# The mixer of a macaron layer, rebuilt: projection in plain fp32, all tiles first, scores ahead of the convolution, three convolution tiles on VectorE

**Profiler page.** The page is one execution under the profiler, slowest core; times in us unless marked ns, Lnnn a source line. Parts: engine busy times, 40 slices in busy tenths (PEclk is TensorE's granted clock), DMA queues, the critical chain, the costliest instruction groups (busy, mean ns, idle before and its releaser), DMA issues.

```text
span 442.5 us, 6980 instructions; the slowest of 8 cores (439.4 to 442.7 us)
## 1 busy us (share of the span) xinstructions
PE 393.6 (89%) x2218; PEld 314.0 (71%) x2218; DVE 302.1 (68%) x530; ACT 222.6 (50%) x338; POOL 19.3 (4%) x45
## 2 busy tenths in 40 slices
PE   3825999999999999998899799978589999999993
PEld 1614968776877687763689799855468888788872
DVE  2355956777775977676448778885495877968853
ACT  5225643434343434354477377573665566656621
POOL 2000000000000000000051051100000000000000
PEclk9956999999999999999699799989977888888887
DMA  6999999999999999999999624944999999997001
GB/s 195 327 348 338 335 341 347 270 321 348 341 327 324 335 310 330 334 350 322 331 345 335 255 96 118 298 156 142 304 279 293 292 313 319 331 293 192 0 0 47
DMA packets 17029, 120.39 MB, mean 272 GB/s; under 512 B 1889, under 2 KB 2017, under 8 KB 2530
## 3 DMA queue, kind: packets, MB, share of 16 engines
q1 hardware_dynamic: 16994, 119.95, 83.1%
HBM read 119.42 MB, written 0.52 MB: 271 GB/s over the span
## 4 chain that ended last, share of the span: by engine, by line
PE 72%; DVE 9%; issue 6%; ACT 6%; DMA 4%; SPq 1%; DVEq 1%; ACTq 0%
PE pgu L1278 18%; PE py L1329 9%; PE pgu L1276 7%; PE ph L1341 5%; PE pgu L1400 4%; PE pgu L1401 4%; PE pgu L1405 4%; DMA raw<-ada 4%; PE ph L1462 3%; PE py L1306 3%; PE py L1308 3%; PE py L1307 3%; DVE w_lo L717 2%; ACT w_hi L444 1%; PE pgu L1280 1%
## 5 line engine op out<-in xcount | busy, mean ns | idle before, releaser
L717 DVE TENSOR_TENSOR w_lo<-raw,w_hi 128x2048 fp32r<-128x2048 f32 x64 | 145.2, 2284 | 15.2 <-ACT w_hi L444 15.2
L1278 PE MATMUL pgu<-h,w_hi 128*128 128x384 f32 (+1 forms) x464 | 146.2, 382 | 8.3 <-DVE w_lo L723 8.3
L444 ACT ACTIVATE w_hi<-raw 128x2048 fp32r<-128x2048 f32 (+1 forms) x68 | 124.7, 1855 | 0.0
L1276 PE MATMUL pgu<-h,w_lo 128*128 128x192 f32 (+1 forms) x406 | 104.3, 257 | 0.7 <-DVE h L852 0.7
L1278 PEld LDWEIGHTS pgu<-h,w_hi 128*128 128x128 f32 x464 | 87.4, 193 | 13.7 <-issue 13.7
L1276 PEld LDWEIGHTS pgu<-h,w_lo 128*128 128x128 f32 x406 | 79.4, 196 | 1.0 <-issue 1.0
L732 DVE SCALAR_TENSOR_TENSOR raw<-raw,silu_c 128x1024 f32<-128x1024 f32 x36 | 43.5, 1219 | 6.0 <-DMA raw<-ada 6.0
L1329 PE MATMUL py<-raw,hf_buf 128*128 128x512 f32 x88 | 42.3, 605 | 0.0
L1400 PE MATMUL pgu<-w_hi,h 128*128 128x512 f32 x88 | 40.0, 454 | 1.2 <-ACT h L512 1.2
L1401 PE MATMUL pgu<-w_lo,h 128*128 128x512 f32 x88 | 38.5, 438 | 0.0
L524 ACT ACTIVATE gB<-pgu 128x192 f32<-128x192 f32 x22 | 7.3, 331 | 54.5 <-PE pgu L1278 54.5
(11 more groups left out here) (211 smaller groups left out, 481.2 us busy)
## 6 DMA issues: line engine op xcount, KB each, us to landing
raw<-ada SPq DMA_DIRECT2D x36, 1024.0 KB, 12.7
raw<-gu SPq DMA_DIRECT2D x22, 1024.0 KB, 15.2
raw<-dn SPq DMA_DIRECT2D x22, 1024.0 KB, 10.6
raw<-g SPq DMA_DIRECT2D x22, 1024.0 KB, 7.8
raw<-w_in SPq DMA_DIRECT2D x7, 1024.0 KB, 14.5
raw<-w_out SPq DMA_DIRECT2D x4, 1024.0 KB, 13.1
x_own_sb<-x_own SPq DMA_DIRECT2D x1, 512.0 KB, 5.3
y<-x_own_sb SPq DMA_DIRECT2D x2, 256.0 KB, 2.2
```

The source lines that it names most:

```text
L444: act_fn(split_of(b)[0][:, first:end], src[:, first:end], ACT.Copy).then_inc(hi_r, 1)
L717: TTo(lo, raw_at(b)[0], hi.bitcast(F32), ALU.subtract).then_inc(lo_r, 1)
L1276: mm(to, wlo[:, w], h_hi, start=False, stop=False)
L1278: last = mm(at, whi[:, w], h_k, start=k == 0, stop=k == KT - 1)
```

**Old kernel.**

- median of 2 runs: 445.56 us (444.33 to 446.8)
- the profiled execution's own time: 444.42 us
- its span, slowest core (core 6): 442.7 us; the cores have 439.4 to 442.7
- busy on that core: TensorE 393.6, VectorE 302.1, ScalarE 222.6, GpSimd 19.3 us
- moved by DMA: 120.39 MB, 272 GB/s on average

**Task.**

```python
def sublayer(x, i, fn):
    shift, scale, gate = mod[:, 3 * i], mod[:, 3 * i + 1], mod[:, 3 * i + 2]
    h = rms_norm(x, norm_pre[l, i]) * (1.0 + scale) + shift
    return x + RES_WEIGHTS[i] * gate * rms_norm(fn(h), norm_post[l, i])

def token_mixer(h, w_in, conv_w, conv_b, conv_ln_g, conv_ln_b, sinks, w_out):
    z = h @ w_in                                    # 1024 x 1792
    conv_out = conformer_conv(z[..., :o1], z[..., o1:o2], ...)   # GLU, causal depthwise conv of
                                                    # width 31, LayerNorm over 512 channels, swish
    attn_out = swa_sink_attention(z[..., o2:o3], z[..., o3:o4], z[..., o4:], sinks)
    return jnp.concatenate([conv_out, attn_out], axis=-1) @ w_out
```

**Patch.** The names stand for what they did before; what is new:

- The in-projection is plain float32. Its input is `h2` (one float32 copy, no split), written straight from the transposed x by ScalarE and VectorE; its weights are the landed raw blocks, so the 7 "in" blocks are no longer split, and their raw slots are freed by TensorE's use. A tile is 8 matmuls instead of 16, with no low half to copy and add: `gated` and `glu` read the tile in PSUM.
- x is scaled by its inverse norm on VectorE in full width (`own_hat`, 128x1024) and then transposed in TensorE's transpose mode, where a matmul with a diagonal matrix stood.
- The order on TensorE: ten tiles (b and a of the four channel tiles, k, v), 12 taps of channel tile 3, the four q tiles, v's transposes, the scores, ada group 1 (four blocks), the other 19 taps, LayerNorm sums, softmax transposes, gate broadcast, product with v, out-projection of the attention half first and of the convolution half second.
- VectorE convolves channel tiles 0 to 2 (93 taps), TensorE only tile 3 (31 taps); GpSimd's share of the diagonals shrinks with it, and its LayerNorm step moves to VectorE. ScalarE makes the gate's diagonal.
- The order of `STREAM`: the gate's four ada blocks come ahead of all "in" blocks, the first five blocks of the second feed-forward come ahead of six ada blocks. (2, 3) of the out blocks are loaded and used first.
- Ada groups 2 and 3 are multiplied around the last transposition, three blocks of group 3 behind it. The first split of unit 1 of the second feed-forward stands ahead of the residual.
- In the second feed-forward the transposition of the last unit goes between the two halves of the down rows of the unit before it.

```diff
-DIAGS = 24
+DIAGS = 19
...
+CONV_DVE, CONV_PE = (0, 1, 2), (3,)
+OUT_ORDER = (2, 3, 0, 1)
...
-MIX = [("in", 2), *GROUPS[0], *GROUPS[1][:2], ("in", 3), *GROUPS[1][2:], ("in", 4), ("in", 5), ("in", 6), ("out", 0), *GROUPS[2],
-       ("out", 1), ("out", 2), ("out", 3), ("g2", 0, 0), ("g2", 0, 1), *GROUPS[3]]
+MIX = [*GROUPS[0], ("in", 0), ("in", 1), ("in", 2), ("out", 2), ("out", 3), ("in", 3), ("out", 0), ("in", 4), ("in", 5),
+       ("out", 1), ("in", 6), *GROUPS[1], ("g2", 0, 0), ("g2", 0, 1), ("g2", 1, 0), ("g2", 1, 1), ("dn", 1, 0),
+       *GROUPS[2], *GROUPS[3]]
...
-WEIGHTS = [b for b in STREAM if b[0] != "ada" and b[:2] != ("dn", 0)]
+WEIGHTS = [b for b in STREAM if b[0] not in ("ada", "in") and b[:2] != ("dn", 0)]
...
+        h2 = work[:, D + D // 2:3 * D].rearrange("p (k t) -> p k t", k=KT)
+        hat_own = (ybuf, xn, xn)
+        hat_halo = (xn[:, D // 2:D], ybuf[:, 0:D // 2])
...
+            def h2_part(j, at, src):
+
+                return act_fn(h2[:, j, at], src, ACT.Identity, bias=modcol[:, 3, j:j + 1], scale=amul[:, 1, j:j + 1])
+
+            def mixer_input():
+
+                a.wait_ge(mods_r, mods_at(4))
+                for jj in (0, 2):
+                    a.wait_ge(to_mm, jj + 1)
+                    for i in range(2):
+                        last = h2_part(2 * jj + i, slice(HALO, T), own_bank(jj)[:, i * OWN:(i + 1) * OWN])
+                    last.then_inc(h2a_r, 1)
+                a.wait_ge(th_mm, 1)
+                for j in range(4):
+                    last = h2_part(j, slice(0, HALO), halo_bank(0)[:, j * HALO:(j + 1) * HALO])
+                last.then_inc(h2a_r, 1)
...
+            gated(0)
+            split_hi(("out", 3))
+            tap_diags(0, 6)
+            gated(1)
+            split_hi(("out", 0))
+            mixer_gate_diag()
+            gated(2)
+            split_hi(("out", 1))
+            tap_diags(6, 12)
+            gated(3)
+            tap_diags(12, DIAGS)
+            for ti in range(GLU, GLU + 3):
+                evict(ti)
...
+            exps(0)
+            group_rows(1)
+            a.wait_ge(tap_mm, PE_TAPS)
+            for n, ct in enumerate(CONV_PE):
+                last = act_fn(cacc[:, ct, :], ph[:, P * n:P * (n + 1)], ACT.Identity, bias=convb_col[:, ct:ct + 1])
+            last.then_inc(conv_a, 1)
+            exps(1)
...
+            glu(0)
+            modulation(5, 0, KT, 0)
+            conv_taps(6)
+            split_lo(("out", 3))
+            glu(1)
+            conv_taps(15)
+            glu(2)
+            conv_taps(10)
             split_lo(("out", 0))
+            glu(3)
+            conv_taps(TAPS * CT)
+            alibi(0)
+            alibi(1)
             split_lo(("out", 1))
             dve.wait_ge(mean_mm, 1)
             for ct in range(CT):
                 last = STT(cacc[:, ct, :], ph[:, 512:640], -1.0 / CONV, cacc[:, ct, :], ALU.mult, ALU.add)
             last.then_inc(cen_r, 1)
-            gate_diag(1)
-            tile(GLU + 2)
-            split_lo(("out", 2))
-            modulation(7, KT // 2, KT, 2)
+            weights(0)
+            weights(1)
...
+                    last = nc.tensor.transpose(t_bank(s, j // 2)[:, at - OWN:at], hat_own[s][:, j * P:(j + 1) * P], ident[:, :])
...
-            def rows_out(tiles, first, stop, done=None):
+            def rows_out(tiles, first, stop, done=None, between=None):
 
 
                 for n in range(2):
+                    if n and between is not None:
+                        act_rows(between)
...
+            def part(ti, tiles):
+
+                b = ("in", ti // 2)
+                src, landed, count = raw_at(b)
+                pe.wait_ge(landed, count)
+                w = src[:, (ti % 2) * D:(ti % 2 + 1) * D]
+                at = slice(HALO if TILES[ti][0] == "q" else 0, T)
+                for k in tiles:
+                    last = mm(bank(ti % 4)[:, at], w[:, k * P:(k + 1) * P], h2[:, k, at], start=k == 0, stop=k == KT - 1)
+                if k == KT - 1:
+                    last.then_inc(proj_mm, 1)
 
             def tile(ti):
-                b = ("in", ti // 2)
-                if ti % 2 == 0:
-                    wait_split(pe, b)
-                if ti >= 4:
-                    pe.wait_ge(tile_r, ti - 3)
-                hi, lo = (x[:, (ti % 2) * D:(ti % 2 + 1) * D] for x in split_of(b))
-                project(bank(ti % 4), 1, hi, lo, own=TILES[ti][0] == "q").then_inc(proj_mm, 1)
-
-            def first_tiles():
-
-                b = ("in", 0)
-                wait_split(pe, b)
-                for jj in range(4):
-                    pe.wait_ge(h_lo_r, 4 + jj + 1)
-                    for ti in range(2):
-                        hi, lo = (x[:, ti * D:(ti + 1) * D] for x in split_of(b))
-                        last = project(bank(ti), 1, hi, lo, range(2 * jj, 2 * jj + 2))
-                        if jj == 3:
-                            last.then_inc(proj_mm, 1)
-
-            def conv(i):
-                ct = CONV_PE[i]
+
+                if ti >= 12:
+                    pe.wait_ge(kvq_r, ti - 11)
+                elif ti >= 4 and ti % 2:
+                    pe.wait_ge(u_r, ti // 2 - 1)
+                elif ti >= 4:
+                    pe.wait_ge(pth_r, ti // 2 - 1)
+                part(ti, range(KT))
...
+            pe.wait_ge(h2a_r, 3)
+            pe.wait_ge(h2v_r, 1)
+            part(0, range(0, 4))
+            pe.wait_ge(h2v_r, 3)
+            part(0, range(4, KT))
+            for ti in range(1, GLU + 2):
                 tile(ti)
...
+            conv(0, 12)
+            for ti in range(GLU + 2, NT):
+                tile(ti)
...
+            group_mm(1, range(4))
+            conv(12, TAPS)
...
+            gate(1)
...
+            for kt in (*range(CT, KT), *range(CT)):
                 out_rows(kt)
-            group_mm(3, range(4))
+            pe.wait_ge(gb_r, 2)
+            group_mm(2, range(2))
+            group_down(1)
+            group_down(2)
+            group_mm(3, range(0, 1))
+            pe.wait_ge(mods_r, mods_at(7))
             transposes(2)
+            group_mm(3, range(1, 4))
...
```

500 lines of the change are left out of this document (234 added, 266 removed).

**Predicted.** TensorE's instructions and the chains between its pieces were taken to bound the mixer. Sum: 444.4 - 17.7 + 1.2 - 1.2 = 426.7, told as 427 us with the median's small excess; range 420 to 436.

**Effect.** The edit saved 4.5% of the run time.

The changed kernel took 427.79 us (median of 11 runs; the kernel before 446.14, median of 10), where 427.0 us was forecast. In some of its runs the cores of one die were held back by a lower clock (seven of the eleven, from 426.4 to 433.5 us and once 469.91), so the ratio is taken over the others: 0.955, 95% interval 0.951 to 0.959, 4.5% faster; the ratio of the two medians is 0.959. The profiled execution took 427.51 us, its slowest core (3) 425.7.

A forecast was written before the change was run, and what follows sets the result against it.

The forecast's parts named there:

- Head: Mixer start at 205.5 us to first in-projection tile: starts at 217.1 instead of 220.3, 3.2 us won.
- TensorE's string: Mixer, first tile to last tap: 47.0 us of TensorE work plus 1.7 for a low-clock spell, ending at 265.8.
- VectorE keeps up: Mixer: VectorE's taps, scores and split end at 266.2, hidden with 1.3 us to spare before the mean at 267.5.
- Tail: LayerNorm and softmax, last tap to first out-projection matmul: 11.7 us, to 277.5, with softmax ahead of LayerNorm.
- Out-projection: Eight feature tiles take 12.9 us, one low-clock spell included; ends at 290.4 instead of 308.1, 17.7 us won.
- To the second feed-forward: Stage of 10.6 us between out-projection and second feed-forward: 1.2 us lost in all, bounds 0 and 4.
- Second feed-forward: Same instructions; moving the last unit's transposition between down rows wins 1.2 us; weights hidden with some 3 us.
- late weights: Rival: weights reach the second feed-forward late as DMA idles longer in the mixer; 429 to 434 us, chance 0.10.
- The clock: Rival: low-clock spells last twice as long at tiles, out-projection and second feed-forward start; 5 us more, 432, chance 0.10.
- Slower, because plain fp32 loses the high clock: Rival: in-projection tiles all run at 1.2 GHz, 33.7 us more less 1.7 counted; 459 us, chance 0.04.
- VectorE as the bound: Rival: VectorE's 93 taps cost 0.35 us instead of 0.30 and LayerNorm's step about 1; 430 us, chance 0.05.

The follow-up runs named there:

- the second group: Four follow-up runs on one chip, with the kernel before (439.0 us) and the changed kernel unedited (423.9 us, ratio 0.965).
- conv2: Changed kernel with one channel tile of the convolution given back from VectorE to TensorE; 429.33 us, ratio 0.989 to the kernel before.
- scores_late: Changed kernel with the attention scores back behind the LayerNorm mean sums and centring; 425.7 us, ratio 0.980 to the kernel before.
- cols_late: Changed kernel with half of group 0's column products moved behind the halo transposes; 423.0 us, ratio 0.972 to the kernel before.
- tail_undo: Changed kernel with the second feed-forward's last two activation transposes put back behind its last but one pair of down rows; 438.76 us, ratio 0.983.
- light_weights: Changed kernel loading only half of each second feed-forward gate and up block from the third unit on; 426.91 us, ratio not given.
- third group: Four edits of the changed kernel run on another chip, beside the kernel before at 446.3 us; the changed kernel itself did not run there.
- gap_group: Changed kernel with two of group 1's four blocks moved into TensorE's gap between mean and variance; 422.26 us, ratio 0.972.
- before_again: The kernel before, unedited, run again for a profile on another chip; 439.0 us, 434.37 us in its profile.
- plain_turn: Changed kernel with the mixer input's sixteen transposes done as plain fp32 matmuls against the identity; 437.35 us, ratio 0.983.

**Why the prediction was right, and which steps were not.**

The total came out 0.8 us from the measured one, but three of its terms were off by 1.7 us or more and made up for each other, so that closeness is luck; in the second group the same kernel took 423.9. What held is the mechanism: the out-projection ends at 291.5 us instead of 308.1. Of these 16.6 us, undoing the third channel tile on VectorE gives back 7.3 at O (conv2) and undoing the place of the scores 3.8 (scores_late). The plain fp32 format of the projection, the full-width scaling with transposes, and the order of the halves of the out-projection were not undone one by one, so their shares of the rest are argued and not shown.

- *Head*: forecast first tile at 217.1, measured 218.8 on core 3 (216.8 to 220.5 over the cores). The scaling step took 0.75 us: I had 0.9, the estimate from the Trainium skill ("VectorE: DVE Perf Modes", the perf-mode tier table) was 0.65, and the measurement lies between. The miss is that I had put group 0 wholly into the wait for the norms. Half of its column products stood between the own and the halo transposes, 1.71 us at the low clock; cols_late, where they stand behind, has the first tile at 11.9 to 12.0 us after F on cores with that clock, instead of 13.4.
- *TensorE's string*: forecast 48.7 us from first tile to last tap, measured 48.0. A tile's matmul is 0.33 us, q tiles, scores, group 1 and taps came as in the sum, the spell cost the 1.7 us. It was three times as long (10.2 us) as the one of the kernel before (3.4), but two thirds of it lay ahead of the tiles. conv2 confirms the price of the taps (7.2 for 7.0). This holds for the first two chips of the experiments too; on the third, at 0.81, T to M took 7.9 us more (tail_undo), which was no term of mine.
- *VectorE keeps up*: last tap forecast for 259.6, measured 260.2; split end 266.2 and 266.8; wait for the mean 1.3 and 1.85. A tap costs 0.264 us here instead of the 0.30 of the earlier trace rows, which made room for a later start. This was the thinnest step, and it held.
- *Tail*: 11.7 forecast, 11.9 measured. That the scores are worth it is shown by scores_late (3.8 us at the first out-projection matmul).
- *Out-projection*: 12.9 and 12.8, with a low spell. All eight cores had a spell in the tail, and only three had this second one; on the other five 11.1 was enough. The term fits the slowest core, not the mean of 11.8.
- *To the second feed-forward*: forecast 11.8 us, measured 13.6, inside the bounds I gave but not at the value. Three blocks of group 3 behind the transposes ran at the low clock, 4.43 us for 2.7.
- *Second feed-forward*: forecast 122.8 us from first matmul to the end of the span, measured 120.6 on core 3. I carried over the clock of the earlier trace rows, 0.73 and 0.81; it was 0.81 in both parts. The units were 9.7 us apart as forecast but for the first step (10.9, with 0.89 us of idle time ahead of a transposition) and two in the middle (10.1 and 11.8), which were about as long before. The transposition between the rows brought 1.0 of 1.2 (tail_undo).

Of the rivals, *late weights* came true on the cores at clock 1.00, where some 4 us are due to them (light_weights), and did not decide because others, at 0.81, ended later. The rate I had taken for the supply, 303 GB/s, was not the supply: after the change 339 to 347 GB/s flow in slices 31 to 37, and slices of the first feed-forward had 341 to 350 already before. *The clock* came true at the head and at the stage ahead of the second feed-forward, for about 3 us in all. *Slower, because plain fp32 loses the high clock*, did not happen in this profile: 0.96 over the 48 us of tiles, and the rest of the loss is the spell at their start. On the third group's chip the tiles of three kernels did run at 0.81 on all cores, far above the 0.5 that this rival took. *VectorE as the bound* did not happen, but gap_group shows its wait for the mean shrink to nothing with 1.7 us less on TensorE.

**What to carry to other kernels.**

When engines take turns on a path, write one as a string of instructions without gaps, and compare its end with the end of every engine that works beside it; the one that is 1 to 2 us earlier is the next bound. A move that shifts light work on TensorE also shifts its low-clock spell, so ask what will stand under it: on waits it cost at most 0.4 us here, on dense matmuls 1.6. When a feed-forward streams its weights, look at the transfer queue in the stage ahead of it: a standstill there is paid later, and most on the cores at the high clock, whose TensorE stood idle for 6.5 to 8.9 us in the second feed-forward (0.6 to 2.2 on those at 0.81 throughout, in the changed kernel's two profiles). And measure a change on more than one chip: this one is worth 2 to 4.5%.

**What the runs showed of the hardware.**

- The granted clock of one and the same stage was 1.00 or 0.81 depending on chip and core, for tens of us: in the kernel before the second feed-forward had 0.81 on eight cores in one profile, 1.00 on six in another; in the third group the in-projection tiles had 0.81 too. The kernel before took 435 us on one chip and 446 on another, a difference of more than half of the effect measured here; where profiles of it exist (before, before_again), this clock in the second feed-forward accounts for most of the difference (103.1 and 117.4 us of it on core 2).
- With transposes in the head the spell at half clock (1.2 GHz) lasted 6.8 or 10.2 us on 88 cores; in the kernel before, with matmuls in their place, 3.4 (6.8 on one core of 16). With the transposes as plain matmuls (plain_turn) it lasted 3.4 us on two cores and 6.8 to 13.7 on six, so their mode alone does not decide it.
- With all eight cores streaming weights, one core's rate stood at 339 to 347 GB/s for seven slices of the page, 74 us; the 303 GB/s before the change was therefore not the limit of the supply.
